# Constant products in TensorE's waits, and the router's products of block 0 ahead of block 1's transposes

## The diff under test

A new helper `keep_clock(n, label)` waits for the PSUM bank of the named later use and then writes n products of two constant tiles (`ident`, 128x128, and `negd`, 128x384, float32) into it, with no signal to a reader; the real product overwrites them. It is called at seven places of the program text, and `pass_start` holds the same loop with four products. In layer 1 the router's products of block 0 are issued between the transposes of block 0 and the wait for block 1; before, all of them came after both blocks' transposes.

```diff
+            def keep_clock(n, *label):
+
+                b = bank_for(*label)
+                for _ in range(n):
+                    pe.matmul(b[:, 0:3 * P], ident, negd, start=True, stop=True)
...
                 else:
                     for tb in range(TB):
+                        if tb == 0:
+                            keep_clock(3, "hT", 0, 1, 0)
                         pe.wait_ge(S("h_ready"), 2 + tb + 1)
                         block_transposed(tb, "hT", 0, 1)
...
                 for lv in range(9):
+                    if lv == 1:
+                        keep_clock(2, "lev", l, 1, 0)
                     pe.wait_ge(S("lev_qk"), 9 * l + lv + 1)
...
                 done(ins, "glu", l)
+                keep_clock(3, "y", l, 0, 0)
                 pe.wait_ge(S("ssm_out"), L)
                 y_out(0, ys, [("wout", l, 0)])
...
                     done(ins, "wo", l, i)
-                for g in range(4):
-                    tb, kk = divmod(g, 2)
+                for tb in range(TB):
+                    if tb == 1 and l == 0:
+                        keep_clock(6, "hT", l, 0, 2)
                     pe.wait_ge(S("h_ready"), 4 * l + tb + 1)
-                    transposes(("hT", l, 0, g), [h_t[:, tb, P * k:P * (k + 1)] for k in range(4 * kk, 4 * kk + 4)])
+                    block_transposed(tb, "hT", l, 0)
+                    if l == 1:
+                        pe.wait_ge(S("router_in"), 16)
+                        b = bank_for("router") if tb == 0 else bank[plan[("router",)][0]]
+                        for k in range(KD):
+                            if k % 4 == 0:
+                                taken(pe, "hT", 1, 0, 2 * tb + k // 4)
+                            ins = mm(b[:, NE * tb:NE * tb + NE], hTr[:, k, tb * P:(tb + 1) * P], wrt[:, k, :],
+                                     k == 0, k == KD - 1)
                 if l == 0:
+                    keep_clock(2, "fg", 0)
                     for g in range(4):
                         taken(pe, "hT", 0, 0, g)
...
                 else:
-
-                    pe.wait_ge(S("router_in"), 16)
-                    b = bank_for("router")
-                    for tb in range(TB):
-                        for k in range(KD):
-                            if k % 4 == 0:
-                                taken(pe, "hT", 1, 0, 2 * tb + k // 4)
-                            ins = mm(b[:, NE * tb:NE * tb + NE], hTr[:, k, tb * P:(tb + 1) * P], wrt[:, k, :],
-                                     k == 0, k == KD - 1)
                     done(ins, "router")
+                    keep_clock(4, "rank")
                     pe.wait_ge(S("routed"), 1)
                     b = bank_for("rank")
...
             def pass_start(x):
+                b = room_e(x, "xe", 0)
+                for _ in range(4):
+                    pe.matmul(b[:, 0:3 * P], ident, negd, start=True, stop=True)
                 gather(x, 1 if x.second == 0 else NE + 2)
```

## What the kernel has to compute

```python
for l in range(DEPTH):
    proj = h @ w_in[l]
    u, hq, hf, hi, hg, cq, ckv, kidx, widx, gates = jnp.split(proj, split_at, axis=-1)
    y_ssm = s5_branch(u, ...)
    y_hg = hgrn2_branch(hq, hf, hi, hg, ...)
    y_att = dsa_branch(cq, ckv, kidx, widx, ...)
    g = jax.nn.sigmoid(gates).reshape(bsz, seq, N_BRANCHES, D_MODEL)
    mixed = g[:, :, 0] * y_ssm + g[:, :, 1] * y_hg + g[:, :, 2] * y_att
    h = layer_norm(DEEPNORM_ALPHA * h + mixed @ w_o[l], ln_g[l, 0], ln_b[l, 0])
    if l % 2 == 0:
        ffn = swiglu(h, ffn_w_gate[l // 2], ffn_w_up[l // 2], ffn_w_down[l // 2])
    else:
        logits = h @ router
        top_val, top_idx = lax.top_k(logits, 2)
        top_w = jax.nn.softmax(top_val, axis=-1)
        ffn = sum over e of gate_e * swiglu(h, wg[e], wu[e], wd[e])
    h = layer_norm(DEEPNORM_ALPHA * h + ffn, ln_g[l, 1], ln_b[l, 1])
```

## The kernel as it stood

| what | before |
|---|---|
| device time, median of 3 runs | 1780.8 us (1780.72 to 1798.79) |
| profiled execution: its own time, its span | 1794.01 us, 1792.3 us |
| mean granted TensorE clock of the profiled execution | 0.972 |
| PE busy | 1712.9 us (96%) |
| DVE busy | 1255.0 us (70%) |
| ACT busy | 911.5 us (51%) |
| POOL busy | 269.0 us (15%) |
| HBM traffic | 253 GB/s over the span |

### Profiler output for the unedited kernel

How to read it: one execution, slowest core, us unless ns; L and a number is a source line. 1 busy time by engine, 2 the same in 40 slices (tenths; PEclk the granted TensorE clock), 3 DMA queues, 4 the chain that set the end, 5 groups by cost and what they waited for, 6 DMA issues and landing times.

```text
span 1792.3 us, 23006 instructions
## 1 busy us (share of the span) xinstructions
PE 1712.9 (96%) x8610; PEld 1450.8 (81%) x8610; DVE 1255.0 (70%) x1177; ACT 911.5 (51%) x788; POOL 269.0 (15%) x411
## 2 busy tenths in 40 slices
PE   7989998999999999899999999999999999999994
PEld 6878778999888777778888888888888888888883
DVE  1183735445414665558889889889889888898895
ACT  2221003533221210257777777777777777777772
POOL 6810521384130044100000000000000000000000
PEclk9998999999999999889999999999999999999997
DMA  9532138655355313549999999899999899998990
GB/s 243 178 104 71 55 116 214 209 184 187 101 156 157 111 37 119 210 166 378 368 330 376 336 356 373 323 368 369 323 373 376 321 370 347 349 375 323 370 375 36
DMA packets 229329, 454.07 MB, mean 253 GB/s; under 512 B 7904, under 2 KB 78560, under 8 KB 229264
## 3 DMA queue, kind: packets, MB, share of 16 engines
q1 hardware_dynamic: 227120, 448.33, 70.4%
q0 software_dynamic: 2144, 4.86, 1.7%
HBM read 452.10 MB, written 1.05 MB: 253 GB/s over the span
## 4 chain that ended last, share of the span: by engine, by line
PE 89%; DVE 4%; issue 2%; POOL 1%; ACT 1%; DMA 1%; DVEq 0%; SPq 0%; ACTq 0%; POOLq 0%
PE bank L947 82%; PE bank L1311 2%; PE bank L1375 1%; DMA raw<-in_w_in_dram 1%; PE bank L1146 1%; PE bank L994 1%; ACT split L772 1%; PE bank L1156 1%; DVE y_l L1769 1%; PE bank L1394 0%; DVE score L1511 0%; POOL stat L631 0%; DVE work L1518 0%; PE bank L1395 0%; DVE h_t L1457 0%
## 5 line engine op out<-in xcount | busy, mean ns | idle before, releaser
L1443 DVE TENSOR_TENSOR split<-raw,split 128x2048 fp32r<-128x2048 f32 x336 | 768.2, 2291 | 112.1 <-ACT split L772 108.5
L772 ACT ACTIVATE split<-raw 128x2048 fp32r<-128x2048 f32 x336 | 643.6, 1918 | 226.2 <-PE bank L947 226.2
L947 PE MATMUL bank<-split,xe_h 128*128 128x512 f32 x1792 | 576.4, 394 | 1.1 <-DVE xe_l L1734 1.1
L947 PEld LDWEIGHTS bank<-split,xe_h 128*128 128x128 f32 x1792 | 337.7, 188 | 72.0 <-issue 1.4
L947 PE MATMUL bank<-split,xe_l 128*128 128x512 f32 x896 | 349.8, 390 | 0.0
L947 PE MATMUL bank<-split,et_h 128*128 128x512 f32 x896 | 286.8, 391 | 2.1 <-DVE et_l L1755 2.1
L947 PE MATMUL bank<-hT,raw 128*128 128x256 f32 x960 | 217.6, 386 | 0.0
L630 POOL TENSOR_SCALAR stat<-stat 128x1 f32<-128x1 f32 (+1 forms) x10 | 1.9, 194 | 1376.4 <-DVE stat L1451 1158.9
L947 PEld LDWEIGHTS bank<-hT,raw 128*128 128x128 f32 x960 | 183.2, 193 | 29.6 <-issue 3.8
L947 PEld LDWEIGHTS bank<-split,et_h 128*128 128x128 f32 x896 | 169.0, 189 | 37.5 <-DVE et_l L1755 2.3
L947 PEld LDWEIGHTS bank<-split,xe_l 128*128 128x128 f32 x896 | 169.1, 189 | 33.5
(11 more groups left out here) (330 smaller groups left out, 1719.1 us busy)
## 6 DMA issues: line engine op xcount, KB each, us to landing
raw<-in_moe_w_gate_dram SPq DMA_DIRECT2D x112, 1024.0 KB, 5.3
raw<-in_moe_w_up_dram SPq DMA_DIRECT2D x112, 1024.0 KB, 5.6
raw<-in_moe_w_down_dram SPq DMA_DIRECT2D x112, 1024.0 KB, 5.1
raw<-in_w_in_dram SPq DMA_DIRECT2D x36, 1024.0 KB, 5.2
raw<-in_ffn_w_gate_dram SPq DMA_DIRECT2D x11, 1024.0 KB, 5.4
raw<-in_ffn_w_up_dram SPq DMA_DIRECT2D x11, 1024.0 KB, 5.4
raw<-in_ffn_w_down_dram SPq DMA_DIRECT2D x11, 1024.0 KB, 4.9
raw<-in_w_o_dram SPq DMA_DIRECT2D x8, 1024.0 KB, 5.2
```

The source lines that it names most:

```text
L772: act.activation(whi[(N_SPLIT + j) % SPLIT], raw[s], ACT.Copy).then_inc(S("hi_full"), 1)
L947: ins = pe.matmul(dst, lhs, rhs, start=start, stop=stop)
L1443: dve.tensor_tensor(wlo[m], raw[s], whi[m].bitcast(F32), ALU.subtract).then_inc(S("lo_full"), 1)
```

## A guess before measuring

Up to 783 us a chain through TensorE and the VectorE, ScalarE and GpSimd steps it awaits bounds the kernel, then TensorE streaming experts' products; 2, 2, 2, 1 and 1, together 8 us off 1780.8, give 1773 us, 8 in 10 within 1763 to 1782.

## Measured

The edit hardly moved the run time (-0.45%).

| | before | with the change |
|---|---|---|
| median device time | 1786.64 us (1780.56 to 1798.79, 20 runs) | 1779.93 us (1777.74 to 1782.76, 20 runs) |
| ratio, 95% interval | | 0.9955 [0.9939, 0.9971] |
| profiled execution: its own time, its span | 1794.01 us, 1792.3 us | 1777.74 us, 1775.9 us |
| mean granted clock in it | 0.972 | 0.986 |

The kernel became 0.45% faster: 8.0 us by the ratio, 6.7 us by the medians. The two profiled executions differ by 16.3 us, because the one of before is among its long ones and the one of after is the shortest of twenty. Before's times come in groups: of 35 runs beside the experiments 11 lie from 1780.7 to 1781.9 us, 9 from 1785.8 to 1787.8, 13 from 1791.6 to 1793.0 and 2 at 1798.6 and 1798.8. So the traces say where time can go, and only the medians say how much on average.

A forecast was written before the change was run, and what follows sets the result against it.

The forecast's parts named there:

- five terms: Gains of 2 us ahead of output products, 2 first layer norm, 2 gather, 1 router products, 1 behind gather and layer 1.
- The size of a constant product: In TensorE's waits: a 384-column fp32 product takes about 0.31 us; two to six fill 0.6 to 1.9 us, under most waits.
- The idle that stays: TensorE idle time left, above all before the rank products and ahead of layer 1, will let the clock fall in part.
- The start of layer 1 and the experts' products behind the gather: Products behind the gather and the start of layer 1 together bring 1 us.
- Gather, 2 us of 3.6: First gather took 7.10 us at half clock, 3.53 later: 3.6 to win, 2 counted, as routing still leaves TensorE idle.
- First layer norm, 2 us: Behind the first layer norm 3.1 us were lost at clock 0.66; 2 us come back.
- Gated product, 2 us: Clock 0.81 for 9 us costs 1.7 us ahead of the output product; about 1 us back per layer, 2 together.
- Router products moved ahead, 1 us: Layer 1's router products end some 5 us sooner, but VectorE waited only 1.04 us for them, so 1 us.

## Review

### Why the prediction was right, and which of its steps were not

**The main cause.** The change made the kernel faster because wide products in TensorE's waits keep or bring back its granted clock. With the constant products alone the kernel took 1780.8 us (ratio 0.9959 to before), with both parts 1779.9 us (0.9955); with the same products cut to 8 columns it took 1791.3 us (1.0020), and with the reordered router products alone 1791.0 us (1.0018). The mean granted clock of an execution was 0.983 to 0.986 with the full change, 0.969 to 0.982 before and 0.969 to 0.979 with the narrow products.

Three stretches were alike in every profiled execution. From the end of layer 0's output product to the end of the dense feed-forward the kernels with wide products there took 190.8 to 190.9 us and those without 192.9 us. From there to the first long projection of layer 1 it was 16.3 and 19.2 us, and from the end of layer 1's output product to the second group of 72 matmul records in the experts 45.1 to 46.9 us and 50.4 to 50.9 us. Between the kernel before and the full change these are 2.1, 2.9 and 5.0 us, together 10.0 us.

The prediction, 1773 us between 1763 and 1782 us, rested on the clock, and its sum of 8 us lies beside the 8.0 us of the ratio. That closeness is partly luck. Its five terms, 2, 2, 2, 1 and 1 us, measured 3.4, 2.1, 3.3, 0 and 4.0 us between the two profiled executions, and other stages gave some of it back. The time itself came out 6.9 us above the forecast, because the starting point was low.

**The size of a constant product: wrong.** The prediction put 0.31 us on a float32 product of 384 columns, from 43 matmul records in 9 us. But a float32 product shows as two records: three products were six records and 2.10 us, six took 4.04 us, 0.67 us each. So the bursts do not fill less than most of the waits, as the prediction said, but nearly all of them: TensorE's idle time ahead of the gated product fell from 2.27 to 0.33 us. In the Trainium skill, the page "FP8 and Floating Point Precision", section "TensorE Precision Notes", says that true FP32 takes four passes through the array; as an estimate from that page, 4 x 384 columns at 2.4 GHz are 0.64 us, and the trace's 0.67 us agrees.

**"The idle that stays" lets the clock fall in part: wrong ahead of layer 1, right around the routing.** The prediction expected the clock to fall in part before the rank products and ahead of layer 1. Three constant products filled the wait ahead of layer 1 but for 0.41 us, and its clock stayed at 1.00. Around the routing and the first gather it was 0.57, 0.86 and 0.81 in three stretches of 9 us. The start of layer 1 and the experts' products behind the gather, counted together as 1 us, brought 2.9 us (19.18 to 16.29 us) and 1.1 us (20.33 to 19.27 us from the first expert product to the second group of 72).

**Gather, 2 us of 3.6: too low.** It took 3.80 us for 7.10 us, 3.3 us. Its clock depends on the bursts shortly ahead of it, before the rank products and before the gather: with those two and the reorder alone the gather also took 3.80 us. The two were not tried apart, and the clock was already at 1.00 for the rank products between them.

**First layer norm, 2 us: right.** From the output product's end to the dense feed-forward's end before took 192.95 us, and with the change 190.83 us; without the products there or with narrow ones it stayed at 192.9 us.

**Gated product, 2 us: 3.4 us in the profiles, but it can't be counted on.** In each layer the gated and the output product took 34.81 us for 36.50 us. But in three kernels without wide products there (the reorder alone, the 8-column products, and the bursts around the first gather alone) they took 34.81 us in five of six cases anyway. By these traces the bursts insure against a loss that comes in some executions only.

**Router products moved ahead, 1 us: wrong, nothing.** The prediction had them end some 5 us sooner. With nothing but the reorder the last of them ended 12.1 us behind the output product, only 1.3 us sooner than the 13.4 us of before. ScalarE was splitting weights when block 0's transposes were done, so TensorE stood idle for 3.5 us ahead of block 0's products, and these held block 1's transposes back by 1.8 us. The 1.04 us that VectorE had waited went away, but what it did first came later. From the output product's end to VectorE's copy of the result 13.60 us passed for 13.52 us before. By the traces the reorder is worth 1.6 us, and only beside the constant products, as it lets the burst ahead of the rank products start 1.6 us earlier (11.8 us behind the output product, not 13.4 us) and end as they fall due.

**Not in the sum: what was left or given back.** The stages that were compared in the two profiled executions add up to 13.4 us, and the medians differ by 6.7 us: the profiled execution of before lies 7.4 us above its median, that of after 2.2 us below. Two things keep the full change above what it could reach. One lies behind the levels (the nine steps of small products in the gated recurrence) of layer 0, where it still ran at half clock: the attention's and the recurrence's outputs took 9.71 us, and 6.45 us at full clock. With four more constant products a layer in the waits there, the kernel took 1775.0 us, 5.0 us less. The other is the burst at the levels, which waited for a bank release: the real products started at 126.5 us, without the burst at 124.8 us.

**The starting point.** 1780.8 us was the median of three runs; over twenty it is 1786.6 us. Counted from the group of short executions, 1780.7 to 1781.9 us, the change brings about 1 us; most of the average gain is that executions of 1786 to 1799 us no longer occur, since the full change stays within 1777.7 to 1782.8 us. No short execution of before was profiled, so how the 10.0 us of the three stretches go with that 1 us is not shown. The half clock behind the levels, which cost the full change about 5 us, is likely part of it.

**What stays open.** Why an execution of the kernel before loses clock at one place and not at another was not shown; nor was why the products at the levels narrow the scatter (without them the same kernel ran from 1769.8 to 1785.3 us). The traces do show one place of large steps: from the attention's second output behind the levels to the gated product a layer took 72.1 to 72.4 us in nine of the sixteen cases of the eight profiled executions and 77.0 to 80.3 us in seven, a step like the 6 us between before's groups. Kernels with and without wide products stood on both sides. In the Trainium skill, the page "TensorE: Matmul & The Clock Gate", section "What's actually happening", says that the activity monitor's window runs freely and does not start anew with a kernel, so that the same kernel meets it at another phase. Before's groups of times are in keeping with that, but no run here tests it.

### What to carry to other kernels

When a kernel bound by TensorE loses granted clock behind its waits, fill the waits with wide products into a bank that is free when the wait begins, and size them by their measured time, so that they end just before the real work. A burst whose bank is released only as the wait ends, or that queues behind late real products, goes onto the chain. And ask for many runs before trusting one profile: here two executions of the same kernel differed by 18 us, more than twice the gain that was to be explained.

### What the runs showed of the hardware

- Narrow products did not bring the clock back. The router's products of 8 columns ran for 6.6 us on end in the kernel before, and the granted clock was 0.50 from 749.6 to 756.3 us, all through them. With 8-column products in the waits the gather stayed at 7.10 us, though the four just ahead of it show as 1.85 us of work, for 2.83 us with 384 columns. Four products of 384 columns ahead of the rank products began at half clock, and the rank products behind them ran at full clock, two records in 0.39 us for 0.60 us before.
- A clock fall is not bound to a long wait. Behind the levels waits of 1.57, 0.83, 0.34 and 1.06 us were followed by half clock in some executions and not in others: the same 56 records took 6.45 us, or anything from 9.7 to 11.7 us.
